# Gathers of four choices of 32 tokens, and value sums in 32-column blocks

### What is the reference?

```python
def block(xb):
    qh = (xb @ w_q).reshape(PEER_BLOCK, PEER_HEADS, 2, PEER_DQ // 2)
    scores = jnp.einsum('thcd,chkd->thck', qh, sub_keys).astype(jnp.float32)
    sv, si = lax.top_k(scores, PEER_TOPK)
    cand = (sv[:, :, 0, :, None] + sv[:, :, 1, None, :]).reshape(PEER_BLOCK, PEER_HEADS, -1)
    cidx = (si[:, :, 0, :, None] * PEER_N_KEYS + si[:, :, 1, None, :]).reshape(PEER_BLOCK, PEER_HEADS, -1)
    best, pos = lax.top_k(cand, PEER_TOPK)
    idx = jnp.take_along_axis(cidx, pos, axis=-1)
    gate = jax.nn.softmax(best, axis=-1).astype(xb.dtype)
    hid = jax.nn.gelu(jnp.einsum('thkd,td->thk', expert_u[idx], xb), approximate=False)
    return jnp.einsum('thk,thkd->td', gate * hid, expert_v[idx])
```

### What was edited?

Each gather now brings four choices for 32 tokens: partition `32*k4 + t` holds choice `4*j + k4` of token `32*tg + t`. For that, ScalarE moves the chosen indices and gates between partitions (`pm`: 16 small copies per unit), GpSimd turns the indices into integers and spreads the gates over 32 columns (`rg`), and the token rows are loaded into `hnx` in four copies, one per group of 32 partitions, for each of the four groups of tokens. The matrix of weights is 128x32, and a slot's sum goes to 32 of the 128 rows of PSUM; the two slots of a pair and the two halves of the value row stand in four different column blocks. All sums are done on TensorE; VectorE's accumulation and its product with the gates are gone. The sum of a pair follows its own dot products and the two front places behind them, ahead of the next pair's. There are eight row buffers instead of ten, eight matrices instead of four, and the weights of the final norm are loaded once.

```diff
-RING = 10
-DIAGS = 4
+RING = 8
+DIAGS = 8
+QUART = 32
...
+def quarter(u, s):
+
+    return 2 * (s // 8) + s % 2 if ROUNDS[UNITS[u][0]][0] == "t" else 0
...
             order.append(("dot", u, g, 0))
             close_round()
-            if prev is not None:
-                weigh_pair(*prev)
             order.append(("dot", u, g, 1))
             order.append(("gelu", u, g))
+            order.append(("diag", u, g))
...
+            placing = g == 7 and u + 2 < len(UNITS) and ROUNDS[UNITS[u + 2][0]][0] == "t"
+            if placing:
+                order.extend(("pm", u + 2, k4) for k4 in range(2))
             order.append(("front", u, g, 0))
-            if prev is not None:
-                finish_pair(*prev)
             if g in PARTS[SLOTS[u]] and u + 2 < len(UNITS):
                 choice_part(u + 2, PARTS[SLOTS[u]][g])
             order.append(("front", u, g, 1))
-            prev = (u, g)
...
+            finish_pair(u, g)
...
                     if tile_kind == "t":
-                        sp.dma_start(hn_cur[:, r % 2, :], k.hn_dram[c * P:(c + 1) * P, :]).then_inc(hn_here[r % 2], 16)
+                        for tg in range(2 * half, 2 * half + 2):
+                            for k4 in range(P // QUART):
+                                sp.dma_start(hnx[k4 * QUART:(k4 + 1) * QUART, tg, :], k.hn_dram[c * P + tg * QUART:c * P + (tg + 1) * QUART, :]).then_inc(hn_here[half], 16)
...
                     if n >= RING:
-                        pool.wait_ge(used if SLOT_ENGINE[n - RING] == "tensor" else acc_done, SLOT_TURN[n - RING] + 1)
+                        pool.wait_ge(used, n - RING + 1)
                     nc.gpsimd.indirect_dma_start(rows[:, n % RING, :], None, k.dram["experts"],
-                                                 bass.IndirectOffsetOnAxis(idx[:, u, s:s + 1], 0)).then_inc(row_here[n % RING], 16)
+                                                 bass.IndirectOffsetOnAxis(idx[:, u, col:col + 1], 0)).then_inc(row_here[n % RING], 16)
+                elif kind == "pm" and at[1] == 3:
+                    u = at[0]
+                    pool.wait_ge(placed_done, pm_of(u))
+                    nc.gpsimd.tensor_copy(idx[:, u, :], placed[:, u % 4, 0, :]).then_inc(idx_done, 1)
+                elif kind == "rg":
+                    u, half = at
+                    if u:
+                        pool.wait_ge(diag_done, BASE[u - 1] + 8 * half + 8)
...
+                        for i in range(2):
+                            col = (2 * half + i) * 4
+                            last = nc.gpsimd.tensor_tensor(spread_gates[:, 8 * half + i:8 * half + 8:2, :], rep32[:, :].unsqueeze(1).to_broadcast([P, 4, QUART]),
+                                                           placed[:, u % 4, 1, col:col + 4].unsqueeze(2).to_broadcast([P, 4, QUART]), ALU.mult)
+                        last.then_inc(rg_done, 1)
...
+                elif kind == "pm":
+                    u, k4 = at
+                    act.wait_ge(choice_done, u + 1)
...
+                    for tg in range(P // QUART):
+                        last = nc.scalar.copy(placed[k4 * QUART:(k4 + 1) * QUART, u % 4, :, tg * 4:(tg + 1) * 4],
+                                              chosen[tg * QUART:(tg + 1) * QUART, u % 2, :, k4 * 4:(k4 + 1) * 4])
...
-                        nc.scalar.activation(diag[:, d % DIAGS, 0:round_rows(r)], eye, ACT.Copy, scale=gg[:, s:s + 1]).then_inc(diag_done, 1)
+                        nc.scalar.activation(diag[:, n % DIAGS, 0:w], spread_gates[:, s, 0:w], ACT.Copy, scale=gel[:, s:s + 1]).then_inc(diag_done, 1)
...
-                        nc.vector.scalar_tensor_tensor(fin[:, :], rows[:, n % RING, D:ROW], gg[:, s:s + 1], fin[:, :], ALU.mult, ALU.add).then_inc(acc_done, 1)
...
                         for half, bank in enumerate(ACC):
-                            last = nc.tensor.matmul(ps[bank][0:round_rows(r), :], diag[:, d % DIAGS, 0:round_rows(r)],
-                                                    rows[:, n % RING, D + half * 512:D + half * 512 + 512], start=first, stop=final)
-                        last.then_inc(used, 1)
+                            for i in range(2):
+                                at = QUART * ((2 * (g // 4) + i + 2 * half) % 4)
+                                last = nc.tensor.matmul(ps[bank][at:at + QUART, :], diag[:, (n + i) % DIAGS, :],
+                                                        rows[:, (n + i) % RING, D + half * 512:D + half * 512 + 512], start=first, stop=final)
+                    last.then_inc(used, 2)
```

More of the change, by code:

```diff
@@ L1412, in with_loads @@
     return out
+def quarter(u, s):
+    return 2 * (s // 8) + s % 2 if ROUNDS[UNITS[u][0]][0] == "t" else 0
 def peer_order():
+    first_pair = {r: min(u for u, (q, _) in enumerate(UNITS) if q == r) for r in range(len(ROUNDS))}
     last_pair = {r: max(u for u, (q, _) in enumerate(UNITS) if q == r) for r in range(len(ROUNDS))}
@@ L1425, in choice_part @@
             order.append(("spread", u))
-    order.append(("hnl", 0))
-    order.append(("hnl", 1))
+    order.append(("hnl", 0, 0))
+    order.append(("hnl", 0, 1))
     order.append(("xl", 0))
+    order.append(("wfl",))
     for part in range(4):
         choice_part(0, part)
+    order.extend(("pm", 0, k4) for k4 in range(4))
     order.extend(("ga", n) for n in range(RING))
+    order.append(("rg", 0, 0))
+    order.append(("rg", 0, 1))
     for part in range(4):
         choice_part(1, part)
-    def weigh_pair(u, g):
-        for kind in ("gg", "diag", "acc"):
-            order.append((kind, u, g))
+    order.extend(("pm", 1, k4) for k4 in range(4))
     def finish_pair(u, g):
@@ L1445, in finish_pair @@
                 order.append(("ga", n))
[L1446 to L1449, removed]
     closing = []
@@ L1459, in close_round @@
             order.append((kind, r))
-        short = r + 1 < len(ROUNDS) and ROUNDS[r + 1][0] == "s"
-        if at == (3 if short else 7) and r + 2 < len(ROUNDS):
-            order.append(("hnl", r + 2))
         if at == 3:
@@ L1466, in close_round @@
                 order.append(("xl", r + 1))
+            closing.pop(0)
+            return
         closing[0][1] = at + 1
-        if at == (3 if short else 7):
-            closing.pop(0)
-    prev = None
     for u in range(len(UNITS)):
+        r = UNITS[u][0]
         for g in range(SLOTS[u] // 2):
@@ L1475, in peer_order @@
             close_round()
-            if prev is not None:
-                weigh_pair(*prev)
             order.append(("dot", u, g, 1))
             order.append(("gelu", u, g))
+            order.append(("diag", u, g))
+            if u == last_pair[r] and r + 1 < len(ROUNDS):
+                if g == 3:
+                    order.append(("hnl", r + 1, 0))
+                if g == 7 and ROUNDS[r + 1][0] == "t":
+                    order.append(("hnl", r + 1, 1))
+            placing = g == 7 and u + 2 < len(UNITS) and ROUNDS[UNITS[u + 2][0]][0] == "t"
+            if placing:
+                order.extend(("pm", u + 2, k4) for k4 in range(2))
             order.append(("front", u, g, 0))
-            if prev is not None:
-                finish_pair(*prev)
             if g in PARTS[SLOTS[u]] and u + 2 < len(UNITS):
@@ L1485, in peer_order @@
             order.append(("front", u, g, 1))
-            prev = (u, g)
-    weigh_pair(*prev)
-    finish_pair(*prev)
+            finish_pair(u, g)
+            if placing:
+                order.extend(("pm", u + 2, k4) for k4 in range(2, 4))
+            if g == 4 and u + 1 < len(UNITS):
+                order.append(("rg", u + 1, 0))
+            if g == 1 and u >= 1 and ROUNDS[r][0] == "t":
+                order.append(("rg", u, 1))
+        if u == last_pair[r]:
+            closing.append([r, 1])
     while closing:
@@ L1497 @@
 LAST_PLACE = 2 * 114
[L1498 to L1503, removed]
 def tail_order(units):
@@ L1516, in tail_order, with emit @@
     heads_at = [0] * len(strands)
-    tensor_load, vector_load, pair = {}, {}, 0
-    def emit(task, cost=0.):
+    def emit(task):
         order.append(task)
@@ L1522, in emit @@
         place_of[task] = place
-        tensor_load[pair] = tensor_load.get(pair, 0.) + cost
-        vector_load[pair] = vector_load.get(pair, 0.) + (CHOICE_COST[task[2]] if task[0] == "ch" else VECTOR_COST.get(task[0], 0.))
         if task[0] in UNIT_KINDS and task not in first_names:
@@ L1538, in take @@
         at += 1
-        emit(task, cost)
+        emit(task)
         return cost
@@ L1561, in run_place @@
                 for n, task in enumerate(tasks):
-                    emit(task, cost / len(tasks))
+                    emit(task)
                 heads_at[i] += 1
@@ L1591, in tail_order @@
             places += 1
-            pair = places // 2
             if start is None and at >= len(front):
@@ L1608, in tail_order @@
     assert at == len(front) and all(i == len(steps) for i, steps in zip(heads_at, strands))
[L1609 to L1629, removed]
+    return order
```

(125 more changed lines are left out.)

51 lines of the change are left out of this document (23 added, 28 removed).

### What does the profiler show before the change?

One profiled execution on the slowest core, in us unless ns is written; L12 is line 12 of the kernel. 1 busy time (PEld: TensorE's weight loads), 2 busy tenths in 40 slices (PEclk: granted clock), 3 DMA queues, 4 the chain that ended last, 5 costly groups with the idle time before them and its releaser, 6 DMA issues.

```text
span 2349.2 us, 24066 instructions
## 1 busy us (share of the span) xinstructions
PE 1955.8 (83%) x7714; PEld 1242.1 (53%) x7730; DVE 1635.5 (70%) x3661; ACT 727.5 (31%) x1768; POOL 668.7 (28%) x628
## 2 busy tenths in 40 slices
PE   7888888989989699988899798597777777677776
PEld 5566555889867566755445686274323323222231
DVE  4677443575554999987756898887667676576764
ACT  4343221454322444433334210213222222222222
POOL 0123112000011222332322343234444434334441
PEclk9899898999999899999999999799999999999999
DMA  7243332546668989999899999999999999999996
GB/s 267 119 173 127 139 121 103 167 139 186 207 234 328 360 315 356 354 376 412 338 359 357 364 416 416 416 408 411 419 420 420 418 419 418 375 409 418 406 405 280
DMA packets 152784, 750.36 MB, mean 319 GB/s; under 512 B 21225, under 2 KB 47401, under 8 KB 83922
## 3 DMA queue, kind: packets, MB, share of 16 engines
q0 software_dynamic: 74880, 545.29, 57.8%
q1 hardware_dynamic: 77778, 203.53, 24.0%
HBM read 717.62 MB, written 31.07 MB: 319 GB/s over the span
## 4 chain that ended last, share of the span: by engine, by line
PE 27%; DMA 26%; DVE 17%; issue 8%; ACT 3%; POOL 0%; DVEq 0%; SPq 0%; ACTq 0%; POOLq 0%
DMA t_rows<-in_experts,t_idx 22%; PE bank L2923 8%; PE bank L2579 7%; DVE t_rows L2522 6%; PE bank L2621 3%; DVE t_fin L2541 3%; PE bank L2581 2%; PE bank L2582 2%; PE bank L2583 2%; DMA wring<-in_w_merge 1%; DVE t_mixed L2324 1%; DMA wring<-in_w_gla 1%; PE bank L2734 1%; ACT t_diag L2234 1%; PE bank L2590 1%
## 5 line engine op out<-in xcount | busy, mean ns | idle before, releaser
L1985 POOL DMA_INDIRECT t_rows<-in_experts,t_idx x520 | 581.4, 1118 | 1339.8 <-PE bank L2923 759.8
L2923 PE MATMUL bank<-t_rows,t_diag 128*128 128x512 f32 (+1 forms) x1528 | 737.7, 629 | 222.3 <-ACT t_diag L2234 222.0
L2522 DVE CUSTOM_DVE_ANT_0 t_rows<-t_rows,t_hn_cur 128x1024 f32<-128x1024 f32 x520 | 632.5, 1220 | 224.6 <-DMA t_rows<-in_experts,t_idx 222.6
L2923 PEld LDWEIGHTS bank<-t_rows,t_diag 128*128 128x128 f32 (+1 forms) x1528 | 287.5, 196 | 642.8 <-ACT t_diag L2234 321.5
L2234 ACT ACTIVATE t_diag<-ident,t_gg 128x128 f32<-128x128 f32 x374 | 131.1, 395 | 434.4 <-DVE t_gg L2529 431.9
L2579 PE MATMUL bank<-t_xs,wring 128*128 128x256 f32 x1024 | 234.3, 386 | 10.4 <-ACT t_last L2019 6.3
L2579 PEld LDWEIGHTS bank<-t_xs,wring 128*128 128x128 f32 x1024 | 196.6, 194 | 48.6 <-issue 19.5
L2541 DVE SCALAR_TENSOR_TENSOR t_fin<-t_rows,t_gg,t_fin 128x1024 f32<-128x1024 f32 x138 | 177.3, 1284 | 10.7
L2221 ACT ACTIVATE t_gel<-t_hid 128x2 f32<-128x2 f32 x260 | 52.9, 203 | 419.1 <-DVE t_hid L2522 418.3
L2309 DVE TENSOR_TENSOR whl<-wring,whl 128x1024 fp32r<-128x1024 f32 x51 | 62.1, 1224 | 59.5 <-ACT whl L1998 59.4
L407 PE MATMUL bank<-xnT,ring 128*128 128x280 f32 x368 | 94.4, 414 | 0.0
(11 more groups left out here) (465 smaller groups left out, 2962.2 us busy)
## 6 DMA issues: line engine op xcount, KB each, us to landing
wring<-in_w_merge SPq DMA_DIRECT2D x80, 512.0 KB, 6.8
wring<-in_w_z SPq DMA_DIRECT2D x32, 512.0 KB, 6.6
wring<-in_w_query SPq DMA_DIRECT2D x32, 512.0 KB, 9.6
ring<-in_w_ssd SPq DMA_DIRECT2D x4, 3072.0 KB, 12.4
wring<-in_w_ssd SPq DMA_DIRECT2D x24, 512.0 KB, 7.6
t_rows<-in_experts,t_idx POOLq DMA_INDIRECT x520, 14.8
s_sst<-in_state_ssd SPq DMA_DIRECT2D x4, 2048.0 KB, 8.0
o_sssd<-s_sst SPq DMA_DIRECT2D x16, 512.0 KB, 2.7
```

Of the source, the lines that this page charges most:

```text
L1985: nc.gpsimd.indirect_dma_start(rows[:, n % RING, :], None, k.dram["experts"], bass.IndirectOffsetOnAxis(idx[:, u, s:s + 1], 0)).then_inc(r ...
L2522: nc.vector.tensor_tensor_reduce(out=v, in0=v, in1=hn_cur[:, r % 2, :], scale=1.0, scalar=0.0, op0=ALU.mult, op1=ALU.add, accum_out=hid[:, ...
L2923: last = nc.tensor.matmul(ps[bank][0:round_rows(r), :], diag[:, d % DIAGS, 0:round_rows(r)], rows[:, n % RING, D + half * 512:D + half * 5 ...
```

### How long did it take before?

| | |
|---|---|
| time, median of 3 (lowest to highest) | 2346.42 us (2345.62 to 2355.18) |
| profiled execution | 2351.01 us, span 2349.2 us |
| busy: PE (TensorE) | 1955.8 us, 83% |
| busy: DVE (VectorE) | 1635.5 us, 70% |
| busy: ACT (ScalarE) | 727.5 us, 31% |
| busy: POOL (GpSimd) | 668.7 us, 28% |
| moved by DMA | 750.36 MB, of it 545.29 MB by the queue of the gathers |
| granted TensorE clock, mean | 0.952 |

### Did it help?

Slower: a run takes 0.59% more time than it did.

The changed kernel takes 2363.47 us (median of 4 executions, 2363.08 to 2363.80), the kernel before beside it 2347.32 us (2345.62 to 2355.18): a ratio of 1.0059, 95% interval 1.0038 to 1.0080. It is 16 us slower. The span of the profiled execution is 2361.8 us, 12.6 us more than before.

What follows compares the result with a forecast made beforehand. The DMA engines were taken to set the pace, with the gathers' bytes unchanged. Terms of -18 + 10 + 4, about -4 us, with 3 us at the end from the last pair's lag, gave 2339 us, range 2310 to 2366.

Steps and rivals of the forecast that it cites:

- The token rows cost 10 us: 4.2 MB more at 419 GB/s: Token-row loads in four rounds: loaded fourfold, 2 MB instead of 0.5 MB, less four norm loads; adds 10 us.
- 15 to 20 us of free DMA time come back in the front part: Between 700 and 1500 us some 38 us of DMA time are free while TensorE holds buffers back; 15 to 20 return.
- Four blocks abreast cost a pair 1.0 to 1.4 us: TensorE, first 114 pairs: 115 to 160 us replace 167 us of choices, 7 to 52 us less work.
- The strongest way to slower: Column blocks run one after another: 114 pairs at 3.5 us put 230 us more on TensorE; kernel about 2450 us.
- Placing the choices delays the first gather by 4 us: Before the first gather: 16 small copies that place the choices delay it by an estimated 4 us.
- Eight buffers keep the queue filled: Gather loop of 20 us instead of 25; a gather lands in 14.8 us, sums wait less, so the queue stays filled.

### Why was the prediction wrong?

The kernel was forecast 7 us faster, 2339 us, with chances of 0.40 for no change and 0.23 for slower, and it came out 16 us slower than the one before beside it, 2363.5 us. The main cause: the token rows are loaded in slices of 32 neighbouring partitions, and while such a load runs the whole DMA traffic slows, gathers too. With the same loads written to every fourth partition instead, and nothing else changed (the tokens then stand beside the wrong choices), the kernel took 2334.9 us in place of 2363.5, 0.72% less than the kernel before.

- *The token rows cost 10 us: 4.2 MB more at 419 GB/s.* This step failed. The bytes were counted rightly (754.66 MB against 750.36 in all), but the rate was taken from the gathers, which write all 128 partitions, and loads into slices were priced by no row. The trace of the kernel before had one that came near: while it loads the rows of the sample tokens into 8 neighbouring partitions at a time, it moves 285 GB/s at a share of 1.02. In the changed kernel the DMA engines had a share of 1.02 and 1.03 at the round ends and moved 300 and 317 GB/s, in place of 420. A 4 KB packet took 223 ns in place of 162, and an 8 KB packet of a gather beside it 414 ns in place of 315. With a single copy of the rows in one load over all partitions the kernel took 2327.2 us: in place of the 10 us forecast the row loads cost 36 us more than that, some 29 for their target and some 8 for their bytes. (Of the 29 us, 24 are lost at the three round ends; 5 go in a stretch without row loads, and why is open.) The Trainium skill, SBUF — State Buffer, section "Door 1: The DMA port swizzle", says that a DMA's bandwidth depends on how many of the 16 SBUF ports its partitions reach; by its map 32 neighbouring partitions reach eight, every fourth partition all sixteen. This case's runs agree in the direction, 300 to 317 against 417 GB/s; that the ports are the mechanism no run here shows by itself.
- *15 to 20 us of free DMA time come back in the front part.* Right, if anything too small. From 1100 to 1300 us the DMA share rose from 0.93 to 0.99, and from 358 to 374 GB/s; with the row loads spread over every fourth partition it moved 393 GB/s. By the 120th of the 520 dot products a late start of 15 us had become a lead of 13 us. Without the cost of the slices the kernel is 18 us faster than the one before beside it (2334.9 against 2352.7 us), where the forecast was 7 us.
- *Four blocks abreast cost a pair 1.0 to 1.4 us.* Right: 1.06 us at the full clock. With only two abreast a pair took 1.91 us, TensorE was busy for 195 of 200 us in its fullest stretch, and the kernel took 2392.8 us, 29 us more than the changed one. The strongest way to slower that was named, blocks one after another, did not happen. The Trainium skill, TensorEngine Tiling (Array Packing), section "Tiling Modes", says that four tiles of 128x32 work independently; the trace agrees, 1.06 us for four abreast and 1.91 for two.
- *Placing the choices delays the first gather by 4 us.* Right in size: the first gather was issued at 697.57 us in place of 686.93, and 6.3 of these 10.6 us were there before, in stages that the change leaves alone. But the first dot product then follows 14.4 us behind the first gather in place of 10.1; no term held these 4 us, they are there with a single copy of the rows too, and their cause was not looked for. How late the start was hardly mattered: kernels that started 10.5 to 16.4 us late had all come to a lead of 13 to 15 us by the 120th dot product.
- *Eight buffers keep the queue filled.* Right for the changed order: with nine buffers (and a single copy of the rows) the kernel took 2327.6 us, with eight 2327.2; ten were not tried. In the old order the step to eight alone costs 8 us (2360.9 against 2352.7 us), so it was the shorter hold, with each sum ahead of the next pair's dot products, or the lighter engines, that paid for the smaller ring; which of the two was not tried.

Left open is why one load over all partitions whose source is repeated four times was slower still: the kernel took 2462.3 us, and VectorE waited 34.7 us for token rows. Each such load was closed by 4 end packets in place of 16, so it seems to have gone out in 4 parts; that this is the reason was not tried.

### What carries over to other kernels?

A transfer's price has a shape, not only bytes: before a load is cut by partitions, look for a row of a load with such a target (here the kernel before had one, the load of the sample tokens), and where the kernel is DMA-bound count what it does to the traffic beside it. A full DMA share is no proof of a full rate; read the GB/s beside it, and follow the same piece of work through both traces to see where a gain is given back. Work taken off the compute engines pays only where a stretch shows free DMA time.

### What did the runs show of the hardware that was not expected?

- Loads into 32 neighbouring partitions slow another queue's transfers: the gathers' packets took 414 ns (1988 to 2002 us) in place of 315 while they ran. The same loads into every fourth partition left them at 315 ns.
- The row load for the sample tokens, 16 DMAs of 32 KB into 8 partitions each, shows it too: the kernel before moved 285 GB/s from 2010 to 2025 us at a share of 1.02, and the changed kernel 339 GB/s from 2300 to 2312 us at 1.03:

```profile
2300.00:2312.00 12.00, 3.87 (x16) 0.40 (x16) 3.70 (x6) 1.40 (x6) 4.80 (x6) 0.50 1.03 339
```

- TensorE's granted clock was 0.50, 1.2 GHz, in the DMA-bound part of the changed kernel (from 1700 to 1900 us TensorE was busy for 77 us of 200; before the change for 152 us, at 0.97). A pair's sum then took 1.94 us in place of 1.06. No cost of it shows: from the 264th to the 376th dot product the changed kernel lost no time against the one before.
